# Loading the next stage's first data in the last work of the stage before, at four borders of a two-layer decoder step

## The edit

At each border the next stage's first inputs get buffers of their own outside the ring they belonged to, and their loads are issued inside the stage before; and the last stores of the stage before are awaited later, inside the next stage, in place of before the barrier.

- A to B: constants, three query/key blocks and the first v block are loaded before the strip that begins the second half of the gates; the constants are cast in A's last work; the Sigmoid table of ScalarE is loaded by a one-column activation.
- C to D: the gain, the identity, the first two weight strips and the first two x blocks (of five) are loaded in C's last tiles. The first weight strip and both x blocks are split there, between the last two tiles' steps. D splits the other three blocks in halves. The small transposes of the convolution's taps and histories move behind the first strip's products.
- D to E, E to F: the last strip store, the last state and output stores are awaited in the next stage; four more weight rows of F are loaded in E.

```diff
+class AheadB:
+
+
+    def __init__(self, nc, io, cat):
+        def at(name, shape, offset, dt=F32):
+            return nc.alloc_sbuf_tensor_at(f"B_{name}", shape, dt, offset=offset)
+
+        self.KB, self.CW = 4, 4 * P
+        self.SMALL, self.V, self.QK = 179872, 181824, 206720
+        self.QK_END = self.QK + 3 * 3 * self.CW * 4
+        self.ident, self.mask_f = at("ident", [P, P], self.SMALL), at("mask_f", [P, P], self.SMALL + 512)
+        self.ident_b, self.mask = at("ident_b", [P, P], self.SMALL + 1024, BF16), at("mask", [P, P], self.SMALL + 1280, BF16)
+        self.bias = at("bias", [P, 2, H0], self.SMALL + 1536)
+        self.one, self.warm = at("one", [P, 1], self.SMALL + 1600), at("warm", [P, 1], self.SMALL + 1632)
+        self.v = at("v_first", [P, self.KB, W0], self.V)
...
+    def load(self, eng, io):
+        load_all(eng, self.s_in, self.loads)
+        for i in range(3):
+            self.load_qk(eng, io, self.qk[i], 0, i // 2, i % 2, self.s_qk[i // 2])
+        self.load_v(eng, io, self.v[:, :, :], 0, self.s_v)
...
+                if s == 2 * NG:
+                    for i in range(2):
+                        sp.wait_ge(s_vo[i], 16 * (NTT // 2 + (1 - i)))
+                    sp.wait_ge(s_rst, 16 * NG * (DB + 1))
+                    ahead.load(sp, io)
...
+            sp.wait_ge(s_go[0], 16 * NG)
             for i in range(2):
-                sp.wait_ge(s_go[i], 16 * NG)
                 sp.wait_ge(s_ko[i], 16 * (NTT // 2 + i))
-                sp.wait_ge(s_vo[i], 16 * (NTT // 2 + (1 - i)))
...
+            dve.wait_ge(ahead.s_in, 16 * len(ahead.loads))
+            dve.tensor_copy(ahead.ident_b[:, :], ahead.ident[:, :]).then_inc(ahead.s_cast, 1)
+            dve.tensor_copy(ahead.mask[:, :], ahead.mask_f[:, :]).then_inc(ahead.s_cast, 1)
+            dve.tensor_scalar(ahead.bias[:, 1, :], ahead.bias[:, 0, :], -1.0, None, ALU.mult).then_inc(ahead.s_cast, 1)
...
-            for c in range(CHUNKS):
-                load_qk(sp, 0, c, 0)
+            for c in range(1, CHUNKS):
                 if c > 1:
+                    load_qk(sp, 0, c, 0)
                     load_qk(sp, 0, c, 1)
-                sp.dma_start(v_all[:, c * KB:(c + 1) * KB, :],
-                             io["v_prompt"].rearrange("o b (t p) h d -> p (o b t) (h d)", p=P)[
-                                 :, c * KB:(c + 1) * KB, :]).then_inc(s_v[c], 16)
+                early.load_v(sp, io, v_rest[:, (c - 1) * KB:c * KB, :], c, s_v[c])
...
+            sp.wait_ge(early.s_gate, 16 * NG)
...
-            load_qk(act, 0, 0, 1)
-            load_all(act, s_in, loads)
             load_qk(act, 0, 1, 1)
             act.wait_ge(s_cast, 3)
+            act.activation(warm[:, :], bias[:, 0, 0:1], ACT.Sigmoid)
...
-            dve.wait_ge(s_in, 16 * len(loads))
-            dve.tensor_copy(ident_b[:, :], ident[:, :]).then_inc(s_cast, 1)
-            dve.tensor_copy(mask[:, :], mask_f[:, :]).then_inc(s_cast, 1)
-            dve.tensor_scalar(bias[:, 1, :], bias[:, 0, :], -1.0, None, ALU.mult).then_inc(s_cast, 1)
...
+class AheadD:
+
+
+    def __init__(self, nc, io, cat):
+        def at(name, shape, offset, dt=F32):
+            return nc.alloc_sbuf_tensor_at(f"D_{name}", shape, dt, offset=offset)
+
+        self.NB, self.TOK = 5, SEQ + NS
+        self.BT, self.FIRST = self.TOK // self.NB, 2
+        self.W, self.X = 24384, 174720
+        slot, block = KC * P * 4, KC * self.BT * 4
+        self.W_END = self.W + 6 * slot
+        self.w_raw = at("w_raw", [P, 2, KC, P], self.W)
+        self.w_hi = at("w_hi", [P, 2, KC, P], self.W + 2 * slot, F32R)
+        self.w_lo = [at(f"w_lo{i}", [P, KC, P], self.W + (4 + i) * slot, F32R) for i in range(2)]
...
+    def load_w(self, eng, io, c, slot):
+        eng.dma_start(self.w_raw[:, slot, :, :], io["w_in_odd"].rearrange("o (k p) n -> p (o k) n", p=P)[
+            :, :, bass.ds(c * P, P)]).then_inc(self.s_w[slot], 16)
+
+    def load_x(self, eng, io, dst, n, s):
+        eng.dma_start(dst.bitcast(F32), io["xT"][:, :, n * self.BT:(n + 1) * self.BT]).then_inc(s, 16)
+
+    def split_hi(self, act, n):
+        act.wait_ge(self.s_xt[n], 16)
+        act.activation(self.x_hi[n][:, :, :], self.x_lo[n][:, :, :].bitcast(F32), ACT.Copy).then_inc(self.s_xhi, 1)
+
+    def split_lo(self, dve, n):
+        dve.wait_ge(self.s_xhi, n + 1)
+        dve.tensor_tensor(self.x_lo[n][:, :, :], self.x_lo[n][:, :, :].bitcast(F32), self.x_hi[n][:, :, :].bitcast(F32),
+                          ALU.subtract).then_inc(self.s_xlo, 1)
...
+            sp.wait_ge(s_tok, 1)
+            sp.dma_start(late.g_odd[:, :], io["norm_odd"].rearrange("o (k p) -> p (o k)", p=P),
+                         allow_slow_non_contiguous=True).then_inc(late.s_in, 16)
+            sp.dma_start(late.ident[:, :], io["consts"][:, cat["ident"][0]:cat["ident"][1]]).then_inc(late.s_in, 16)
+            late.load_w(sp, io, 0, 0)
+            for n in range(late.FIRST):
+                sp.wait_ge(s_xo, 16 * -(-(n + 1) * late.BT // P))
+                late.load_x(sp, io, late.x_lo[n][:, :, :], n, late.s_xt[n])
+            late.load_w(sp, io, 1, 1)
             store_xT(SAMPLE - 2)
             store_h1(SAMPLE - 1)
...
             store_xT(NT)
-            for slot, sem_o in enumerate(s_ho):
-                sp.wait_ge(sem_o, 16 * (NT // 2 + 1 - slot))
-            sp.wait_ge(s_xo, 16 * (NT + 1))
...
             norm(SAMPLE)
+            for n in range(late.FIRST):
+                late.split_hi(act, n)
             x_out(SAMPLE)
...
                 residual(SAMPLE, n)
+            dve.wait_ge(late.s_in, 32)
+            dve.wait_ge(late.s_w[0], 16)
+            dve.tensor_tensor(late.w_raw[:, 0, :, :], late.w_raw[:, 0, :, :],
+                              late.g_odd[:, :].unsqueeze(2).to_broadcast([P, KC, P]), ALU.mult).then_inc(late.s_wg, 1)
+            dve.wait_ge(late.s_wg, 1)
+            dve.tensor_copy(late.w_hi[:, 0, :, :], late.w_raw[:, 0, :, :]).then_inc(late.s_whi, 1)
+            dve.wait_ge(late.s_whi, 1)
+            dve.tensor_tensor(late.w_lo[0][:, :, :], late.w_raw[:, 0, :, :], late.w_hi[:, 0, :, :].bitcast(F32),
+                              ALU.subtract).then_inc(late.s_wlo, 1)
             for n in range(2):
+                late.split_lo(dve, n)
                 residual(NT, n)
...
+            conv = early_rows(ba, ahead)
+            state = io["state_conv"].rearrange("o b r c -> (o b r) c")
+            for n in range(FIRST, NB):
+                sp.wait_ge(late.s_xo, 16 * min(NT + 1, -(-(n + 1) * BT // P)))
+                if n == NB - 1:
+                    for i in range(2):
+                        sp.wait_ge(late.s_ho[i], 16 * (NT // 2 + 1 - i))
+                late.load_x(sp, io, x_lo[n][:, :, :], n, s_xt[n])
+            sp.dma_start(conv[0], io["conv_w"][0, :, 0:SEQ]).then_inc(s_in, 16)
+            sp.dma_start(conv[1], io["conv_w"][0, :, SEQ:CONV]).then_inc(s_in, 16)
+            sp.dma_start(out[0:HB, 0, 0:SEQ], state[:, 0:SEQ]).then_inc(s_in, 16)
+            sp.dma_start(out[0:HB, 1, 0:CONV - SEQ], state[:, SEQ:CONV]).then_inc(s_in, 16)
...
-            load_w(0, 0)
-            load_w(1, 1)
-            for n in range(NB):
-                cols = slice(n * BT, (n + 1) * BT)
-
-                sp.dma_start(xT_lo[:, :, cols].bitcast(F32), io["xT"][:, :, cols]).then_inc(s_xt[n], 16)
...
-            for s in s_o:
-                sp.wait_ge(s, 16 * NST // 2)
+            sp.wait_ge(s_o[0], 16 * NST // 2)
...
-            pe.wait_ge(s_in, 16 * 6)
-
-            for c in range(NCV):
-                half, at = divmod(c * P, SEQ)
-                mm = pe.transpose(p_r[:, c * CW:(c + 1) * CW], out[0:CW, half, at:at + P], ident[0:CW, 0:CW])
-            mm.then_inc(s_pre, 1)
-            for c in range(NCV):
-                half, at = divmod(c * P, SEQ)
-                mm = pe.transpose(p_y[c // 12][:, c % 12 * HB:(c % 12 + 1) * HB], ext[0:HB, half, at:at + P],
-                                  ident[0:HB, 0:HB])
-            mm.then_inc(s_pre, 1)
-            pe.wait_ge(s_prc, 3)
+            def turn_small():
+                conv = early_rows(ba, ahead)
+                pe.wait_ge(s_in, 16 * 4)
+                pe.wait_ge(late.s_in, 32)
+                for c in range(NCV):
+                    half, at = divmod(c * P, SEQ)
+                    mm = pe.transpose(p_r[:, c * CW:(c + 1) * CW], conv[half][:, at:at + P], ident[0:CW, 0:CW])
+                mm.then_inc(s_pre, 1)
...
                     if first:
-                        pe.wait_ge(s_xlo, n + 1)
+                        pe.wait_ge(s_xlo, n + 1 if n < FIRST else FIRST + 2 * (n - FIRST + 1))
...
+                if first:
+                    turn_small()
...
-            for n in range(NB):
-                cols = slice(n * BT, (n + 1) * BT)
+            for n in range(FIRST, NB):
                 act.wait_ge(s_xt[n], 16)
-                act.activation(xT_hi[:, :, cols], xT_lo[:, :, cols].bitcast(F32), ACT.Copy).then_inc(s_xhi, 1)
```

(139 more changed lines are left out.)

90 lines of the change are left out of this document (50 added, 40 removed).

## The computation

```python
# layer 0 (even)
proj = rms_norm(h, norm_g) @ w_in                       # u, q, k, v, gate
pool_y = pool_mix(u, pool_buf, start, w_pool, pool_scale)
q, k = rms_norm(q, q_g), rms_norm(k, k_g)               # per head of 64
sb = stick_breaking(q, k, v, sb_bias)                   # samples: over 2048 cached keys in pages
h = h + (concat([pool_y, sb]) * silu(gate)) @ w_out
# layer 1 (odd)
proj = rms_norm(h, norm_g) @ w_in                       # qkv (3072), z (1024), b, a (8 each)
conv = silu(causal_conv(qkv, width=4))
q, k, v = split(conv)                                   # 8 heads of 128; q, k l2-normed
o, state = gated_delta_rule(q, k, v, g(a), beta(b), state)
h = h + (rms_norm(o, o_g) * silu(z)) @ w_out
```

## Where the time went without the edit

| what | value |
|---|---|
| median of three runs | 3115.4 us |
| profiled execution, span | 3116.5 us |
| TensorE matmuls, busy | 2900.7 us (93%) |
| VectorE / ScalarE / GpSimd, busy | 1579.3 / 1204.9 / 771.7 us |
| D's products (lines 1876 to 1878), 1280 each | 453.5, 449.5, 449.0 us busy |
| D's weight loads for them (line 1876), mean | 188 ns |
| TensorE's first product in F waiting for the low part of the weights | 4.0 us in 7 waits, longest 1.7 |
| a split of an x block in D: ScalarE copy, VectorE subtraction | 2.98 us, 3.62 us |
| bytes moved | 368.81 MB, mean 118 GB/s |

### Its profile

The page is one execution under the profiler, slowest core; times in us unless marked ns, Lnnn a source line. Parts: engine busy times, 40 slices in busy tenths (PEclk is TensorE's granted clock), DMA queues, the critical chain, the costliest instruction groups (busy, mean ns, idle before and its releaser), DMA issues. The chain is left out here.

```text
span 3116.5 us, 56439 instructions
## 1 busy us (share of the span) xinstructions
PE 2900.7 (93%) x21173; PEld 2496.3 (80%) x21173; DVE 1579.3 (51%) x2503; ACT 1204.9 (39%) x2961; POOL 771.7 (25%) x1153
## 2 busy tenths in 40 slices
PE   8999999979999989999699999999976999887999
PEld 6787899958878867755599999998966888775866
DVE  5562134058888954321356555561126777765252
ACT  6421111169999944422311212111224666653000
POOL 2330000046666632222000000000024665641020
PEclk9999999989999989999799999999988999998999
DMA  4443111182440157899511212212234556535233
GB/s 146 128 142 109 41 49 42 55 200 70 100 99 23 38 183 231 252 328 310 181 62 62 82 62 74 70 62 66 83 107 109 134 140 156 133 105 169 95 110 123
DMA packets 402586, 368.81 MB, mean 118 GB/s; under 512 B 83108, under 2 KB 326769, under 8 KB 397189
## 3 DMA queue, kind: packets, MB, share of 16 engines
q1 hardware_dynamic: 386489, 329.96, 35.8%
q0 software_dynamic: 10240, 33.56, 3.3%
q10 hardware_dynamic: 5616, 2.08, 0.4%
HBM read 250.86 MB, written 114.84 MB: 117 GB/s over the span
## 5 line engine op out<-in xcount | busy, mean ns | idle before, releaser
L1876 PE MATMUL D_ps_y<-D_xT_hi,D_w_hi 128*128 128x416 f32 x1280 | 453.5, 354 | 10.1 <-DVE D_xT_lo L2081 10.1
L1877 PE MATMUL D_ps_y<-D_xT_lo,D_w_hi 128*128 128x416 f32 x1280 | 449.5, 351 | 0.0
L1878 PE MATMUL D_ps_y<-D_xT_hi,D_w_lo 128*128 128x416 f32 x1280 | 449.0, 351 | 0.0
L1050 DVE TENSOR_TENSOR_SCAN B_left<-B_ps_z,B_left,B_one 128x512 f32<-128x512 f32 (+3 forms) x272 | 289.9, 1111 | 19.2 <-ACT B_ps_z L1011 16.9
L1098 POOL TENSOR_TENSOR B_a<-B_take,B_left 128x512 f32<-128x512 f32 (+3 forms) x272 | 256.1, 959 | 140.9 <-PE B_ps_a L963 81.3
L1876 PEld LDWEIGHTS D_ps_y<-D_xT_hi,D_w_hi 128*128 128x128 f32 x1280 | 240.8, 188 | 12.9 <-issue 10.2
L1878 PEld LDWEIGHTS D_ps_y<-D_xT_hi,D_w_lo 128*128 128x128 f32 x1280 | 240.9, 188 | 3.2
L1877 PEld LDWEIGHTS D_ps_y<-D_xT_lo,D_w_hi 128*128 128x128 f32 x1280 | 241.5, 189 | 2.0
L1009 ACT ACTIVATE B_take<-B_ps_z,B_bias 128x512 f32<-128x512 f32 (+3 forms) x320 | 209.0, 653 | 25.1 <-PE B_ps_z L953 18.0
L948 PE MATMUL B_ps_z<-B_qk 128*128 128x128 f32 (+3 forms) x928 | 192.1, 339 | 21.5 <-DVE B_bias L1036 20.8
L1011 ACT ACTIVATE B_ps_z<-B_ps_z,B_bias 128x512 f32<-128x512 f32 (+3 forms) x320 | 201.4, 630 | 0.0
(11 more groups left out here) (452 smaller groups left out, 6563.7 us busy)
## 6 DMA issues: line engine op xcount, KB each, us to landing
scratch_strips<-D_out SPq DMA_DIRECT2D x32, 1040.0 KB, 4.7
scratch_turned<-A_turned SPq DMA_DIRECT2D x64, 256.0 KB, 3.0
D_w_raw<-in_w_in_odd SPq DMA_DIRECT2D x32, 512.0 KB, 5.9
B_qk<-scratch_turned SPq DMA_DIRECT2D x30, 384.0 KB, 11.5
scratch_mixT<-A_gate SPq DMA_DIRECT2D x8, 1040.0 KB, 3.9
D_xT_lo<-scratch_xT SPq DMA_DIRECT2D x5, 1664.0 KB, 16.0
A_x<-in_x_prompt SPq DMA_DIRECT2D x16, 512.0 KB, 4.2
C_pg_held<-in_cache_k SPq DMA_DIRECT2D x32, 256.0 KB, 3.5
```

The lines of the kernel that those rows point to most:

```text
L1050: dve.tensor_tensor_scan(buf[:, hh, at:at + w][:, ::-1], p_z[n % Z][:, 0:w][:, ::-1], one[:, 0:1].to_broadcast([P, w]), buf[:, hh, at + w: ...
L1876: pe.matmul(dst, w_hi[:, slot, k, :], xT_hi[:, k, cols], start=(k == 0), stop=False)
L1877: pe.matmul(dst, w_hi[:, slot, k, :], xT_lo[:, k, cols], start=False, stop=False)
L1878: mm = pe.matmul(dst, w_lo[:, slot, k, :], xT_hi[:, k, cols], start=False, stop=(k == KC - 1))
```

## Forecast, written ahead of the run

The prediction took TensorE, busy 93% of the span, as the bound, and its idle time at four borders as the possible gain: 18 + 9 + 3 + 10 = 40 us, from 3115.4 to about 3076 us, range 3060 to 3098.

## Measured

Change in run time: -0.93%.

The changed kernel took 3086.14 us (median of four runs, 3081.82 to 3092.54) against 3115.34 us (four runs) for the kernel before: a ratio of 0.9907, 95% interval 0.9892 to 0.9922, so about 29 us or 0.9% less. On another chip the same kernel later gave 0.9926 (0.9909 to 0.9942), 24 us less. The profiled execution spans 3090.9 us, 25.6 us less than the profiled one before; it is the slowest of the four.

What follows compares the result with a forecast made beforehand.

Steps and rivals of the forecast that it cites:

- The border into attention: Pooling stage to attention: of TensorE's 20.81 us wait for the constants, 3 us of barrier are left, 18 us won.
- The border into the odd projection: Before the odd projection's first product: about 24 of 26.5 idle us could go; net 10 us after what is given back.
- The small transposes among the products: Odd projection: two rounds of small transposes, 2.72 and 2.73 us, now stand among the products, 5.5 us given back.
- The waits for the later x blocks: Odd projection: two blocks hold some 9 us of products, the third lands after 11.3 us or more; 6 us of waiting.
- The even stage's tail: Early loads, 4.4 MB, queue before the even stage's last stores and the last residual's input: 3 us given back.
- The last two borders: Into chunk stage and last stage: TensorE waits 6.21 and 6.49 us behind stores; 4.5 us won at each.
- 3 for the weights: Last stage: 3 us won of the 4.0 us that its first products wait for weights.
- The way to a slower time: Early x loads landing some 20 us late grow the even stage's tail and starve later stages: about 3127 us, slower 0.04.

## Looking back

### Why the prediction was right, and where its sum was not

**The main cause.** The kernel became faster because the stretches between the stages, in which TensorE does next to nothing, shrank by 49 us in the profile (at the four borders 20.8 to 2.7, 28.1 to 3.8, 6.6 to 2.8 and 6.9 to 4.1 us), and the last stage by 4.9 us; TensorE's busy time stayed the same (2900.7 and 2901.2 us). About half of it, 28 us in one profile and 22 in another, was lost again inside the stages behind the borders. With the first border put back alone the kernel took 3099.6 us, with the border into the odd projection put back alone 3100.5, with the last two put back 3093.2, beside 3119.4 us for the kernel before on the same chip. The changed kernel was not timed there; by its ratios on two other chips, 0.9907 and 0.9926, it would take 3090 or 3096 us. So the first two borders each bear part of the gain by these times, and what the last two bear is shown by the traces alone.

**Direction and range.** The prediction was 3076 us, 3060 to 3098, with 0.89 for faster. Measured were 3086.14 us (ratio 0.9907, interval 0.9892 to 0.9922): right in direction and inside the range, with a gain of 29 us where 40 were forecast, and of 24 us on another chip.

**The border into attention, forecast 18 us.** The border gave 18.1. The forecast took it whole, and did not count what comes behind: TensorE ran through the first chunk and waited 3.46 us for ScalarE's late table and 3.94 us for the second chunk's block. Attention took 6.6 us longer (4.6 in a second profile). With the table loaded before any load is issued, and that block's load landed before the other loads go out, both waits vanished and attention took 450.5 us where it took 458.3. That is the first term that was mis-sized: 11.5 in place of 18.

**The border into the odd projection, forecast 24 won and 14.5 given back.** The border gave 24.3. The small transposes among the products took 3.1 us and not 5.5, since they ran at the full clock; but right behind them the granted clock fell to 0.50, and the next strip took 1.7 us more (24.5 in place of 22.8), so that they cost 4.8 us. The waits for the later x blocks were 2.3 us in two waits (0.5 in the second profile), not 6: the two early blocks last some 11 us from D's start, nearly as long as the third block's load and split take. These three, 3.1, 1.7 and 2.3, are 7.1 of the 8.0 us that D took more (6.8 in the second profile): 5.4 us are there when the first strip's convolution begins, and 6.8 at the second strip's. The even stage's tail lost 5.7 us, not 3, and not to the load queue as forecast. When the samples' tile was transposed the lead of the changed kernel was still 10.7 us (1507.9 against 1497.2). It was lost on VectorE, where the two subtractions of 3.62 us stand ahead of the last tile's two residuals. In sum 24.3 - 5.7 - 8.0 = 10.6 us; 10 were forecast, by errors that cancel.

**The last two borders, forecast 9 us and 3 for the weights.** They gave 3.8 and 2.8, and the last stage 4.9, 3.1 of it in the waits for weights (4.0 to 0.9): 11.5 in sum, close to the 12 that were forecast. The forecast of 4.5 us at each border left 1.7 and 2.0 us of the waits; 2.5 and 3.8 us of barrier were left. The step that failed is that nothing was counted against it. The chunk stage took 7.6 us longer (6.0 in the second profile). Some 3.4 to 4.6 us of that stand in one step of the recurrence, in all six profiles of kernels that load 2 MB of the last stage's weights during it, and not in the two of kernels that don't; with both borders undone that step took 14.1 us again (17.4 in the changed kernel). The rest is mixed with dips of the granted clock, at places that differ between runs, and a small loss at the stage's start; it stays open how much of it is the change.

**The way to a slower time** named in the prediction, early x blocks that land some 20 us late and hold ScalarE and VectorE, did not come about: ScalarE waited for no such block in the even stage, and its first copy of one began at 1491.4 us behind work of its own.

**What the sum lacked.** At the first border and the last two, a lead was taken as a gain at the end, while the stage behind it, or the one in which the early loads stand, had waits of its own that the lead ran into. Only at the border into the odd projection was something counted against the lead, and there the total came out near while its parts did not.

### What to carry to other kernels

At a border between stages, price the idle stretch by the row of the first product, and then ask of the next stage which input it needs second, since a lead there only lasts until the first load that was not moved. Early work for the next stage goes behind the current stage's last chain, not in front of it, on each engine and in the load queue: here a subtraction of 3.6 us ahead of a residual of 0.7 and a 2 MB load ahead of small ones cost as much as some borders gave. When a move changes nothing, look at the engines beside it before dropping it: two one-column operations had grown from 0.7 to 5.9 us.

### What the runs showed of the hardware that was not expected

GpSimd was held off by VectorE. With VectorE's two subtractions (two inputs and the output in SBUF, 3.62 us each) moved next to GpSimd's norm of the last tile, its operations on one column took 2.10 and 3.81 us; alone they took 0.19 and 0.54. The first ended at 1492.88 us, as the first subtraction did (1489.21 + 3.62), the second at 1496.77, 0.4 us after the second subtraction (1496.36). With VectorE waiting for them they took 0.19 and 0.54 us again. The Trainium skill, page "SBUF — State Buffer", section "Who interferes with whom", says that a VectorE instruction with two SBUF inputs contends with a GpSimd instruction that reads SBUF, and that the port pair which the two engines share is an exclusive lock; the trace agrees: 5.91 us in place of 0.73.

The same 48 small transposes took 5.3 us of TensorE's time in the border before and 3.1 us among the products. The granted clock was 0.50 in the first case, the lower of its two levels (1.2 GHz), where TensorE had had its last dense products some 18 us earlier and only one tile's transposes since; it was 1.00 in the second (2.4 GHz), in a stretch without a pause. It did not stay there: right behind the transposes the products ran at 0.50 from 1542.7 to 1546.1 us in the changed kernel, with TensorE never idle. So did they in three other profiles with the transposes there, and in two they did not. By windows (us; busy time of TensorE, its weight loads, VectorE, ScalarE and GpSimd; granted clock, DMA share, GB/s) the row of the kernel before:

```profile
1525.00:1531.50 6.50, 5.31 (x48) 5.19 (x48) 0.66 (x3) 0.00 (x0) 0.00 (x0) 0.50 1.10 331
```

and two of the changed kernel, with the transposes and right behind them:

```profile
1538.50:1542.50 4.00, 4.00 (x53) 3.68 (x53) 0.59 (x2) 1.87 (x3) 0.00 (x0) 1.00 0.00 0
...
1542.80:1545.80 3.00, 3.00 (x10) 2.87 (x9) 2.87 (x7) 0.00 (x0) 0.00 (x0) 0.50 0.00 0
```
